# The last RMS norm of a two-block transformer kernel: products with the weight on Pool and VectorE first, the root's scaling on ScalarE and VectorE after

**Profiler page.** How to read it: one execution, slowest core, us unless ns; L and a number is a source line. 1 busy time by engine, 2 the same in 40 slices (tenths; PEclk the granted TensorE clock), 3 DMA queues, 4 the chain that set the end, 5 groups by cost and what they waited for, 6 DMA issues and landing times.

```text
span 847.7 us, 12279 instructions
## 1 busy us (share of the span) xinstructions
PE 834.1 (98%) x4266; PEld 706.4 (83%) x4266; DVE 607.4 (72%) x951; ACT 468.7 (55%) x750; POOL 51.7 (6%) x68
## 2 busy tenths in 40 slices
PE   8999999999999999999999999999999999999996
PEld 7888888888888888877988888888888888888885
DVE  4667655868888888898867995665675766656656
ACT  5547755446555555677744456445445554445443
POOL 3000000102001010110200000010000000000000
PEclk9999999999999999999999999999999999999999
DMA  9765334597999999633764664645543656654641
GB/s 293 247 194 154 118 124 148 165 364 304 360 320 324 331 326 350 211 110 108 240 182 126 177 209 124 174 146 167 181 126 127 202 171 203 214 177 151 211 134 49
DMA packets 87914, 170.48 MB, mean 201 GB/s; under 512 B 6160, under 2 KB 35576, under 8 KB 87872
## 3 DMA queue, kind: packets, MB, share of 16 engines
q1 hardware_dynamic: 82432, 142.56, 52.0%
q0 software_dynamic: 5280, 27.30, 9.4%
q10 hardware_dynamic: 160, 0.07, 0.0%
HBM read 168.84 MB, written 1.05 MB: 200 GB/s over the span
## 4 chain that ended last, share of the span: by engine, by line
PE 94%; DVE 3%; ACT 1%; issue 1%; POOL 0%; POOLq 0%; DVEq 0%; ACTq 0%
PE B L1606 20%; PE B L1608 20%; PE B L1607 20%; PE B L1644 15%; PE B L1646 8%; PE B L1709 2%; PE B L1818 1%; PE B L1728 1%; PE B L1717 1%; PE B L1729 1%; PE B L2001 1%; PE B L2012 1%; PE B L1954 0%; PE B L1631 0%; PE B L1629 0%
## 5 line engine op out<-in xcount | busy, mean ns | idle before, releaser
L1606 PE MATMUL B<-w_hi,xT 128*128 128x512 f32 (+3 forms) x584 | 230.6, 395 | 2.3 <-DVE w_lo L994 1.0
L1608 PE MATMUL B<-w_hi,xT 128*128 128x512 f32 (+3 forms) x584 | 223.9, 383 | 0.0
L994 DVE TENSOR_TENSOR w_lo<-raw,w_hi 128x1024 fp32r<-128x1024 f32 (+3 forms) x155 | 186.3, 1210 | 52.1 <-ACT w_hi L557 50.3
L1607 PE MATMUL B<-w_lo,xT 128*128 128x512 f32 (+3 forms) x584 | 223.4, 382 | 0.0
L557 ACT ACTIVATE w_hi<-raw 128x1024 fp32r<-128x1024 f32 (+3 forms) x155 | 158.4, 1030 | 83.7 <-PE B L1608 81.5
L1606 PEld LDWEIGHTS B<-w_hi,xT 128*128 128x128 f32 x584 | 110.1, 189 | 22.8 <-issue 1.2
L1608 PEld LDWEIGHTS B<-w_hi,xT 128*128 128x128 f32 x584 | 110.0, 188 | 21.8
L1607 PEld LDWEIGHTS B<-w_lo,xT 128*128 128x128 f32 x584 | 110.2, 189 | 19.4
L1644 PE MATMUL B<-xT,w_hi 128*128 128x512 f32 x320 | 113.4, 398 | 0.6 <-DVE Z L1556 0.6
L1570 DVE TENSOR_TENSOR w_lo<-raw,w_hi 128x1024 fp32r<-128x1024 f32 x60 | 71.7, 1222 | 29.0 <-ACT w_hi L961 29.0
L1646 PE MATMUL B<-xT,w_lo 128*128 128x256 f32 x320 | 89.8, 281 | 0.0
(11 more groups left out here) (232 smaller groups left out, 1029.2 us busy)
## 6 DMA issues: line engine op xcount, KB each, us to landing
raw<-in_w_in_dram SPq DMA_DIRECT2D x79, 512.0 KB, 3.7
raw<-in_w_ff_dram SPq DMA_DIRECT2D x64, 512.0 KB, 7.4
Z<-in_w_ada_dram POOLq DMA_DIRECT2D x32, 768.0 KB, 7.6
raw<-in_w_ffn_gate_dram SPq DMA_DIRECT2D x44, 256.0 KB, 3.6
raw<-in_w_ffn_up_dram SPq DMA_DIRECT2D x44, 256.0 KB, 4.4
raw<-in_w_ffn_down_dram SPq DMA_DIRECT2D x20, 512.0 KB, 4.4
raw<-in_w_mix_out_dram SPq DMA_DIRECT2D x8, 512.0 KB, 3.8
raw<-in_w_ple_gate_dram SPq DMA_DIRECT2D x8, 512.0 KB, 4.5
```

The source lines that it names most:

```text
L994: nc.vector.tensor_tensor(w_lo[:, u % SPLIT, :, 0:n], raw[:, st.slot[u], :, 0:n], w_hi[:, u % SPLIT, :, 0:n].bitcast(F32), ALU.subtract).t ...
L1606: nc.tensor.matmul(bank, xh, wh, start=start, stop=False)
L1607: nc.tensor.matmul(bank, xh, wl, start=False, stop=False)
L1608: return nc.tensor.matmul(bank, xl, wh, start=False, stop=stop)
```

**Starting point.**

| | us |
|---|---|
| median of 3 runs | 849.56 |
| the profiled execution | 849.38 |
| its span | 847.7 |
| TensorE busy | 834.1 (98% of the span) |
| VectorE busy | 607.4 (72%) |
| ScalarE busy | 468.7 (55%) |
| Pool busy | 51.7 (6%) |

**Computes.**

```python
def _rmsnorm(x, w):
    xf = x.astype(jnp.float32)
    y = xf * lax.rsqrt(jnp.mean(xf * xf, axis=-1, keepdims=True) + NORM_EPS)
    return (y * w.astype(jnp.float32)).astype(x.dtype)
...
        x = x + gate2 * ffn

    return _rmsnorm(x, final_norm_w)
```

**Patch.** The final norm is done in two steps. A new buffer `normed` in the scratch memory `Z` takes products of `h` with the weight, before the root is known: Pool makes those of the first tile of rows, in two multiplications of 128x512, VectorE those of the second tile. Then the rows are scaled by the root: ScalarE scales both quarters of the first tile and the last quarter (1,1), VectorE the quarter (1,0). Pool's multiplications stand ahead of both roots of this norm in its order. ScalarE's first scaling stands ahead of its last square. SyncE sends out three quarters; ScalarE sends the last from its own queue.

```diff
@@ -395,6 +397,7 @@
         grow2 = z(10752, D)
+        normed = z(12800, TILES, D)
@@ -470,11 +473,10 @@
-            for t in range(TILES):
-                for half in range(2):
-                    sp.wait_ge(sem("y_ready"), TILES + 2 * t + half + 1)
-                    sp.dma_start(out[0, t * P:(t + 1) * P, 512 * half:512 * half + 512],
-                                 h[:, t, 512 * half:512 * half + 512]).then_inc(sem("stored"), 16)
+            for t, half, ready, count in ((0, 0, "out_act", 1), (0, 1, "out_act", 2), (1, 0, "out_dve", 1)):
+                sp.wait_ge(sem(ready), count)
+                sp.dma_start(out[0, t * P:(t + 1) * P, 512 * half:512 * half + 512],
+                             normed[:, t, 512 * half:512 * half + 512]).then_inc(sem("stored"), 16)
             sp.wait_ge(sem("stored"), 64)
@@ -540,9 +542,15 @@
-            for k in (5, 6):
-                for t in range(TILES):
-                    root(k, 1, t, t + 1)
+            for t in range(TILES):
+                root(5, 1, t, t + 1)
+            pool.wait_ge(sem("grow2_in"), 16)
+            for half in range(2):
+                cols = slice(512 * half, 512 * half + 512)
+                pool.wait_ge(sem("h_done"), 17 + half)
+                nc.gpsimd.tensor_tensor(normed[:, 0, cols], h[:, 0, cols], grow2[:, cols], ALU.mult).then_inc(sem("hg_pool"), 1)
+            for t in range(TILES):
+                root(6, 1, t, t + 1)
@@ -970,9 +978,21 @@
+            def final_scale(t, half, weighted, count, name):
+                cols = slice(512 * half, 512 * half + 512)
+                act.wait_ge(weighted, count)
+                act.wait_ge(sem("rstd_done"), 8 + t)
+                nc.scalar.activation(normed[:, t, cols], normed[:, t, cols], ACT.Copy, scale=rstd[:, 6, t:t + 1]).then_inc(sem(name), 1)
+
             for t in range(TILES):
                 for half in range(2):
+                    if t and half:
+                        final_scale(0, 0, sem("hg_pool"), 1, "out_act")
                     squares(6, half, sem("h_done"), 17 + t + half, tiles=(t,))
+            final_scale(0, 1, sem("hg_pool"), 2, "out_act")
+            final_scale(1, 1, sem("hg_dve"), 2, "out_last")
+            act.wait_ge(sem("out_last"), 1)
+            act.dma_start(out[0, P:2 * P, 512:D], normed[:, 1, 512:D]).then_inc(sem("stored"), 16)
@@ -1593,10 +1606,15 @@
             dve.wait_ge(sem("grow2_in"), 16)
-            final_norm(0, (0,))
-            mean_square_of(6, 1, 28)
-            final_norm(0, (1,))
-            final_norm(1)
+            for half in range(2):
+                cols = slice(512 * half, 512 * half + 512)
+                if half:
+                    mean_square_of(6, 1, 28)
+                dve.wait_ge(sem("h_done"), 19 + half)
+                nc.vector.tensor_tensor(normed[:, 1, cols], h[:, 1, cols], grow2[:, cols], ALU.mult).then_inc(sem("hg_dve"), 1)
+            dve.wait_ge(sem("hg_dve"), 1)
+            dve.wait_ge(sem("rstd_done"), 9)
+            nc.vector.tensor_scalar(normed[:, 1, 0:512], normed[:, 1, 0:512], rstd[:, 6, 1:2], None, ALU.mult).then_inc(sem("out_dve"), 1)
```

More of the change, by code:

```diff
@@ L142 @@
     "ffn_minor": "ACT: copies of the minor products of a chunk's gate and up part", "ffn_sums": "DVE: a chunk's gate (odd counts) and up part (even) out of their banks", "ffn_tanh": "ACT: tanh(gate / 2)", "ffn_silu": "DVE: twice silu", "ffn_hid": "DVE: twice the hidden units",     "ffn_hi": "ACT: upper halves", "ffn_lo": "DVE: lower halves", "ffn_out": "PE: the output's banks",
+    "hg_pool": "Pool: first tile's halves times the norm's weight", "hg_dve": "DVE: second tile's", "out_act": "ACT: first tile's halves by their root",
+    "out_dve": "DVE: second tile's first half by its root", "out_last": "ACT: its second half",
 }
@@ L1581, in _ @@
             split_to(U_END - 1)
[L1582 to L1587, removed]
             for t in range(TILES):
```

**Estimate beforehand.** Bound: the chain of waits through TensorE, then VectorE, Pool and output transfers. Turn-taking +1.02 and scalings -0.76 delay the issue by 0.26, with transfer queueing +0.69; 849.38 + 0.69 + 0.18 gives 850.3 us, range 849.1 to 851.5.

**After the run.** Run time stayed within half a per cent, up by 0.15%.

The kernel with the change takes 850.91 us (median of 20 runs, 850.58 to 851.24) against 849.60 us before (20 runs, 849.41 to 849.84): ratio 1.0015, 95% interval 1.0008 to 1.0022. It is 1.3 us slower, which the interval tells from no change and which lies within the 0.2% named in the prediction. The forecast was 850.3.

The account below looks back on a forecast made before the run.

Parts of the forecast that it names:

- the turn-taking: In the tail, VectorE sums with two SBUF inputs wait for Pool's 512-column products (1.25 us each): +1.02 us in total.
- What bounds the tail: After the last matmul, some 7.5 us through VectorE, Pool and output transfers, TensorE idle; only there does the change play.
- the far ends: Extreme lengths for Pool's 512-column product: 1.67 us (half the stalled row) and 2.3 us (no cheaper than 1024 columns).
- rival B: Pool's products much slower at 128 partitions or with a large fixed price; decides from 1.75 us each; chance 0.10.
- +0.69: Predicted delay in us of the last transfer's landing at the program's end, about 848.03 instead of 847.34.
- the signs that the prediction named: Tail marks: Pool rows 1.2 to 1.4 us, two sums 1.1 to 1.4, last sum ending near 842.8, issues within 0.3.
- The scalings behind the root: After the second root, VectorE's multiplication (0.43 us) and ScalarE's copy (0.65) side by side: -0.76 us.
- ScalarE's order: In the tail, ScalarE's scaling copy of (0,0) ahead of its last square costs nothing and fits even without VectorE's delay.
- Transfers: At the end, last two issues 0.23 us apart; the last lands a whole 256 KB transfer (0.67 to 0.7) behind the first.
- rival C: The last two output transfers don't queue, each queue getting its own share of the engines: +0.26, 849.8 us; chance 0.06.
- D: ScalarE's first transfer since the program's start gets going slower than SP's: 850.6 us, 851.1 with queueing; chance 0.06.
- Rival A: Pool's multiplications don't hold VectorE's sums in the tail, the second root stays in place: 849.2 us; chance 0.18.

Follow-up runs that it names:

- e3: Changed kernel plus a one-column Pool product right behind the roots of the norm before, at some 654 us; 850.49 us against 849.66 for the kernel before.
- e6: Changed kernel with the early one-column Pool product, VectorE's product of bank and gate written back to its bank; 849.17 us against 849.50 for the kernel before.
- e1: Changed kernel without Pool's two products, ScalarE scaling tile 0 straight from h; 849.38 us against 849.66 for the kernel before.
- e4: Changed kernel with the last quarter's transfer on SyncE's queue like the others; 850.87 us against 849.66 for the kernel before.
- e2: Changed kernel plus a one-column Pool product just before its two products; 850.50 us against 849.66 for the kernel before.

**Why the prediction was right, and where its sizes were off.**

The prediction was right in its verdict, no change beyond 0.2%, and in its crux, the turn-taking. In size it was 0.6 us short: it had the change at +0.74 us and the runs have +1.31. Its misses don't cancel; nearly all of them lie on the slow side.

**What bounds the tail** held: nothing ahead of it moved but by the scatter of an execution, and the whole loss is in it.

**Turn-taking** held in mechanism and nearly in size. Pool's product takes 1.29 us where 1.25 was taken from the row with its stall out; the far ends, 1.67 and 2.3, are excluded, and with them rival B. A sum after it ends 0.55 behind Pool where 0.56 was taken. Without the late start (e3) the sums are held 0.60 and 0.57, 1.17 together, where the sum had 1.02; e6 puts the whole at 1.18.

**A term was missing**, Pool's late start: the prediction let Pool wake 0.07 us after its signal, as it does for the root. It took 0.52; the runs with one instruction more put its price at 0.31 to 0.39. In the kernel before nothing of the kind stands in the tail: Pool's roots there start 0.08 after their mean squares. This is most of the 0.52 us between +0.69 and +1.21: 0.34 by e3, beside 0.15 in the turn-taking and 0.13 in the scalings, less 0.06 in the root and 0.03 in the transfers. Of the signs that the prediction named, the long sum of 1.70 (for 1.1 to 1.4) and the last sum's end, 843.68, or 843.29 without the shift (for 842.8), are off by this term above all.

**The scalings behind the root** were 0.49 and 0.72 us where 0.43 and 0.65 were taken; the copy with a column of scales out of SBUF is slower than both copies in the earlier trace rows, 0.623 and 0.686. ScalarE also began it 0.10 after the root's end where 0.04 was taken. The gain was 0.63 instead of 0.76. The last root, 0.92 instead of 0.98, gave 0.06 back: it ends 0.40 us after VectorE's product, which takes 0.68 (845.23 to 845.63), as it did after the scaling of 0.74 (843.35 to 843.75).

**ScalarE's order** held: the copy ahead of the last square cost nothing, since the square started 0.03 us after its sum. In e1, where VectorE isn't late, the copy runs 841.58 to 842.30 and the square starts at 842.29, 0.04 after its sum's end (841.56 + 0.69): with its cover gone the copy just fits.

**Transfers** held: the last one lands 2.5 us after its issue, 0.4 longer, because it stands behind the other, whatever queue it comes from; rival C is out by the row itself, and D by e4.

**Rival A** (no turn-taking, 849.2) is out by the long sums; e6 makes it true by moving one operand: 849.17, 0.33 below the kernel before.

The chances gave 0.86 to a result within 0.2%; 850.91 is 1.31 us above 849.60, 0.15%, and inside the range. The interval, 0.08 to 0.22%, is narrow enough to call it slower than before.

**What to carry to other kernels.**

Before work is given to an idle Pool, look at what VectorE does beside it. Here an instruction of VectorE with both inputs in SBUF waited for the rest of Pool's product (1.26 to 1.29 us instead of 0.69), and one that reads a bank didn't; the other way round, Pool's root waited for VectorE's product or scaling (0.92 and 0.98 us instead of 0.54). Where VectorE has just read a bank, let it write its intermediate result back there: it cost 0.01 us and made Pool's products free. Where an input is constant, as the norm's weight, a copy in a free bank did the same for Pool's root of one column. An output at the end of a program is bound by its last transfers as well: 256 KB took some 0.7 us of the DMA engines, and once the data come closer together than that, the rest of what is gained in arithmetic stays in the queue.

**What the runs showed of the hardware that was not expected.**

- Pool's first product starts 0.5 us after its signal instead of 0.15 in the changed kernel and in e4, and an instruction more ahead in Pool's program mends it, however long Pool has rested; a packet of instructions is fetched 0.6 us after the late start, and at 632 us in all kernels without it. This cost 0.3 to 0.4 us on the path that sets the end; its cause is open.
- Pool's product of two inputs takes 0.19 us for one column (e2; 0.28 right behind a root, e3), 0.74 for 256 and 1.29 for 512, on 128 partitions: 2.15 ns a column. A power takes 0.54 for one column.
- A tensor-by-scalar product of 128x512 took 0.49 us on VectorE and a copy with a scale per row 0.72 on ScalarE, both SBUF to SBUF.
